# Input tiles transposed by DMAs from SBUF to SBUF instead of by TensorE

**Profiler page.** How to read it: one execution, slowest core, us unless ns; L and a number is a source line. 1 busy time by engine, 2 the same in 40 slices (tenths; PEclk the granted TensorE clock), 3 DMA queues, 4 the chain that set the end, 5 groups by cost and what they waited for, 6 DMA issues and landing times.

```text
span 1135.8 us, 17858 instructions; the slowest of 8 cores (1126.6 to 1135.8 us)
## 1 busy us (share of the span) xinstructions
PE 1049.5 (92%) x5490; PEld 506.8 (45%) x5490; DVE 619.4 (55%) x968; ACT 533.8 (47%) x709; POOL 152.2 (13%) x193
## 2 busy tenths in 40 slices
PE   4767899999989989999889999999999999999995
PEld 2333454544444445576334444444444444444442
DVE  2355536524432233786963655656565565656577
ACT  4441445657766767767795653222222222223243
POOL 1100103202020110563520210000000000000022
PEclk9888999999999999999889999999999999999999
DMA  8853624514231210641375331313131313122024
GB/s 275 280 152 101 215 77 124 141 47 132 84 108 54 77 39 24 172 131 57 93 225 203 95 130 38 112 38 111 38 112 38 111 39 110 50 99 69 7 112 185
DMA packets 57946, 122.23 MB, mean 108 GB/s; under 512 B 7136, under 2 KB 24160, under 8 KB 57312
## 3 DMA queue, kind: packets, MB, share of 16 engines
q1 hardware_dynamic: 57568, 121.05, 33.9%
q10 hardware_dynamic: 288, 0.06, 0.0%
HBM read 103.65 MB, written 17.37 MB: 107 GB/s over the span
## 4 chain that ended last, share of the span: by engine, by line
PE 78%; DVE 5%; issue 5%; ACT 4%; DMA 4%; SPq 2%; POOL 1%; DVEq 0%; ACTq 0%; POOLq 0%
PE ps_JB L745 18%; PE ps_SA L764 18%; PE ps_SA L579 10%; PE ps_JB L640 9%; PE ps_OB L602 7%; PE ps_SA L721 4%; PE ps_JB L635 3%; ACT sb_BIG L854 2%; PE ps_JB L602 2%; DMA sb_BIG<-x_loc 2%; PE ps_SA L640 1%; PE ps_TB L613 1%; ACT sb_BIG L925 1%; DVE sb_BIG L1281 1%; DMA h_scratch<-sb_BIG 1%
## 5 line engine op out<-in xcount | busy, mean ns | idle before, releaser
L854 ACT ACTIVATE sb_BIG<-ps_SA 128x1024 bf16<-128x1024 f32 (+1 forms) x288 | 279.3, 999 | 85.1 <-PE ps_SA L579 68.4
L764 PE MATMUL ps_SA<-sb_BIG 128*128 128x512 bf16 x1024 | 227.8, 379 | 3.8 <-DVE sb_BIG L1281 2.1
L745 PE MATMUL ps_JB<-sb_BIG 128*128 128x512 bf16 x1024 | 227.0, 379 | 0.9 <-ACT sb_BIG L897 0.9
L897 ACT ACTIVATE sb_BIG<-ps_JB 128x512 f32<-128x512 f32 x128 | 76.2, 596 | 299.8 <-PE ps_JB L745 297.0
L579 PE MATMUL ps_SA<-sb_BIG 80*128 80x512 bf16 (+3 forms) x640 | 178.2, 360 | 15.9 <-ACT sb_BIG L854 11.5
L1281 DVE TENSOR_TENSOR sb_BIG<-ps_SA,sb_BIG 128x1024 f32<-128x1024 f32 x128 | 156.6, 1223 | 52.9 <-PE ps_SA L764 52.7
L764 PEld LDWEIGHTS ps_SA<-sb_BIG 128*128 128x128 bf16 x1024 | 96.7, 98 | 129.4 <-issue 23.8
L745 PEld LDWEIGHTS ps_JB<-sb_BIG 128*128 128x128 bf16 x1024 | 100.0, 98 | 121.6 <-issue 1.8
L1233 DVE TENSOR_TENSOR sb_BIG<-sb_BIG 128x512 bf16<-128x512 f32 x128 | 88.3, 691 | 117.5 <-ACT sb_BIG L897 117.4
L602 PE MATMUL ps_OB<-sb_BIG 128*128 128x512 bf16 (+3 forms) x512 | 135.7, 356 | 8.2 <-DVE sb_BIG L1187 7.9
L640 PE MATMUL ps_JB<-sb_BIG 128*128 128x512 bf16 x544 | 139.5, 390 | 0.7 <-DVE sb_BIG L1120 0.7
(11 more groups left out here) (135 smaller groups left out, 1008.5 us busy)
## 6 DMA issues: line engine op xcount, KB each, us to landing
sb_BIG<-w_m SPq DMA_DIRECT2D x32, 1024.0 KB, 5.1
sb_BIG<-x_loc SPq DMA_DIRECT2D x48, 512.0 KB, 5.6
sb_BIG<-w_in SPq DMA_DIRECT2D x10, 1024.0 KB, 16.6
y<-sb_BIG SPq DMA_DIRECT2D x16, 512.0 KB, 2.6
sb_BIG<-r_scratch SPq DMA_DIRECT2D x16, 256.0 KB, 4.3
sb_BIG<-k_scratch SPq DMA_DIRECT2D x8, 512.0 KB, 4.8
sb_BIG<-wtap SPq DMA_DIRECT2D x8, 512.0 KB, 4.9
sb_BIG<-w_out SPq DMA_DIRECT2D x8, 512.0 KB, 6.0
```

What stands on the lines that cost most here:

```text
L745: ins = pe.matmul(JB[ft % 2][:], lhsT=W1B[fb % 2][:, k, ft * 128:(ft + 1) * 128], rhs=HN[:, k, 512 * tc:512 * (tc + 1)], start=(k == 0), s ...
L764: ins = pe.matmul(SA[ti % 2][:, half * 512:(half + 1) * 512], lhsT=FF[:, ii % 2, ft, 128 * ti:128 * (ti + 1)], rhs=W2B[:, fb % 2, ft, half ...
L854: a_exp.on(act.activation(out=PTb[:, wi % 3, 0:w], in_=SA[wi % 2][:, 0:w], func=AF.Exp, scale=0.125))
L897: a_rl.on(act.activation(out=rl[:, ft % 2, :], in_=JB[ft % 2][:], func=AF.Relu))
```

**Old kernel.**

| | us |
|---|---|
| median of 3 runs | 1139.94 |
| the runs | 1137.26, 1139.94, 1176.12 |
| profiled execution, its time | 1137.32 |
| profiled execution, span of the slowest core | 1135.8 |
| spans of the eight cores | 1126.6 to 1135.8 |
| TensorE busy | 1049.5 (92%) |
| VectorE busy | 619.4 (55%) |
| ScalarE busy | 533.8 (47%) |
| GpSimd busy | 152.2 (13%) |

**Task.**

```python
xn = rms_norm(h, g_mix_norm[l])
proj = xn @ w_in[l]
q, k, v, u = jnp.split(proj, [ATTN_WIDTH, 2 * ATTN_WIDTH, 3 * ATTN_WIDTH], axis=-1)
...
attn = moba_attention(q, k, to_heads(v))
conv = conformer_conv(u, b_glu[l], w_dw[l], b_dw[l], g_conv_ln[l], b_conv_ln[l])
mixed = jnp.concatenate([attn, conv], axis=-1)
h = h + mixed @ w_out[l]
hn = rms_norm(h, g_mlp_norm[l])
ff = jnp.square(jax.nn.relu(hn @ w_mlp_in[l]))
h = h + ff @ w_mlp_out[l]
...
return rms_norm(h, g_final)
```

**Change tried.** The twelve tiles of chunk 0 and of chunk 1's first group keep the TensorE transposes. From tile 12 on, `sc` writes the bf16 tile into the front of each half of the input tile's own buffer, and SyncE issues two transposing DMAs of 128 x 512 from there into `xnT`. The PSUM bank, the transposes and the copy fall away for these tiles. The load that reuses an input buffer waits for the transposing DMAs and stands one or two groups of the list later.

```diff
+NPE = 12
...
+        def xn_buf(j):
+
+            rows = xn[:, j % 2, :] if j < NPE else BIG[:, xrow_off[x_slot(j)] // 2: xrow_off[x_slot(j)] // 2 + 2048]
+            return rows.rearrange("p (a c) -> p a c", a=2)[:, :, 0:512]
...
+                G[min(g + 1 + lag, len(jobs))].append(("tr", j))
                 if x_next(j) is not None:
-                    G[g + 2].append(("ldx", x_next(j)))
-                G[min(g + 1 + lag, len(jobs))].append(("tr", j))
+                    G[min(g + 2 + lag, len(jobs))].append(("ldx", x_next(j)))
...
+        def wait_tr(eng, j):
+
+            if j < NPE:
+                wait_read(eng, ("tr", j))
+            else:
+                eng.wait_ge(d_tr[j % 4].h, 32 * ((j - NPE) // 4 + 1))
...
-                if kind == "tr":
+                if kind == "tr" and item[1] < NPE:
...
-                                wait_read(pe, ("tr", j))
+                                wait_tr(pe, j)
...
-                    if j >= 2:
+                    if 2 <= j < NPE:
                         dve.wait_ge(t_tr.h, j - 1)
-                    v_xn.on(dve.tensor_scalar(out=xn[:, j % 2, :], in0=x_buf(j), scalar1=rs, scalar2=None, op0=ALU.mult))
-                elif kind == "tr" and evac_engine(item) == "v":
+                    v_xn.on(dve.tensor_scalar(out=xn_buf(j), in0=x_buf(j).rearrange("p (a c) -> p a c", a=2), scalar1=rs, scalar2=None, op0=ALU.mult))
+                elif kind == "tr" and item[1] < NPE and evac_engine(item) == "v":
...
                     if x_use(j):
-                        sp.wait_ge(v_xn.h, max(i for i in range(j) if x_slot(i) == x_slot(j)) + 1)
+                        prev = max(i for i in range(j) if x_slot(i) == x_slot(j))
+                        if prev < NPE:
+                            sp.wait_ge(v_xn.h, prev + 1)
+                        else:
+                            wait_tr(sp, prev)
                     src = xh_tiles[i] if p == 8 else x_tiles[4 * chunk_of(p) + i]
                     d_x[x_slot(j)].on(sp.dma_start(out=x_buf(j), in_=src), 16)
+                elif kind == "tr" and item[1] >= NPE:
+                    j = item[1]
+                    p, i = TILE[j]
+                    sp.wait_ge(v_xn.h, j + 1)
+                    sp.wait_ge(t_proj.h, last_job[p - 2] + 1)
+                    for a in range(2):
+                        d_tr[j % 4].on(sp.dma_start_transpose(out=xnT[:, p % 2, 4 * a:4 * a + 4, 128 * i:128 * (i + 1)], in_=xn_buf(j)[:, a, :]), 16)
```

More of the change, by code:

```diff
@@ L196, in build_program @@
         hTt = cv.get([128, 2, 512], BF16)
-        xrow = [BIG[:, (off_VF + o) // 2:(off_VF + o) // 2 + 2048].bitcast(F32) for o in (4160, 8256, 20800, 24896, 12480, 29120)]
-        xrow += [xst[:, i, :] for i in range(3)]
+        xrow_off = [off_VF + o for o in (4160, 8256, 20800, 24896, 12480, 29120)] + [off_X + 4096 * i for i in range(3)]
+        xrow = [BIG[:, o // 2:o // 2 + 2048].bitcast(F32) for o in xrow_off]
         def x_slot(j):
@@ L259, in build_program @@
         d_w = [sem("d_w%d" % i) for i in range(10)]
+        d_tr = [sem("d_tr%d" % i) for i in range(4)]
+        d_hT = [sem("d_hT%d" % i) for i in range(4)]
         d_cs = [sem("d_cs%d" % i) for i in range(2)]
@@ L507, in build_program @@
                     n_job += 1
+                elif kind == "tr" and item[1] >= NPE:
+                    continue
                 elif kind == "tr":
@@ L612, in piece @@
                     for k in range(8):
-                        ins = pe.transpose(out=bf8(bank_of[item])[:, k, :], in_=xn[:, j % 2, k * 128:(k + 1) * 128], identity=ident[:])
+                        ins = pe.transpose(out=bf8(bank_of[item])[:, k, :], in_=xn_buf(j)[:, k // 4, k % 4 * 128:(k % 4 + 1) * 128], identity=ident[:])
                     t_tr.on(ins)
@@ L798, in piece @@
                     a_sq.on(act.activation(out=junk, in_=x_buf(j), func=AF.Square, accum_out=st4[:, 0, j % 4:j % 4 + 1]))
-                elif kind == "tr" and evac_engine(item) == "a":
+                elif kind == "tr" and item[1] < NPE and evac_engine(item) == "a":
                     evac_xT(act, item)
@@ L818, in piece @@
                             act.wait_ge(v_xn.h, 24)
+                            for j in range(20, 24):
+                                wait_tr(act, j)
                         a_ev.on(act.activation(out=V4[:, 4 * chunk_of(p) + idx, :, 0:64], in_=b.rearrange("p (h d) -> p h d", h=8), func=AF.Copy))
@@ L1043, in piece @@
                         dve.wait_ge(t_gate.h, 4)
-                        dve.wait_ge(t_tr.h, NT)
+                        for j in range(NT - 4, NT):
+                            wait_tr(dve, j)
                         for s_ in range(2):
@@ L1321, in piece @@
                         pool.wait_ge(v_xn.h, 24)
+                        for j in range(20, 24):
+                            wait_tr(pool, j)
                         p_vone.on(pool.memset(V65[:, 96:128, 64:65], 1.0))
```

**After the run.** Run time went up by 1.3%.

The changed kernel takes 1150.79 us (median of 4 runs, 1150.58 to 1153.59) against 1138.6 us before. One of the four runs before was a slow one (1176.12 us); the recorded ratio, from fast runs alone, is 1.0133, with a 95% interval of 1.0107 to 1.0159, while the plain medians divide to 1.0107. The change makes the kernel slower by about 1.3%, where a slight gain had been forecast; the loss is 12 to 15 us, by the measure taken. The profiled execution took 1150.58 us, its slowest core (core 2) 1149.0 us.

What follows compares the result with a forecast made beforehand. TensorE was taken to set the pace from about 165 to 430 us. The terms -13.4 - 1 + 6 + 4.5 gave about -4 us, so 1136 us, between 1121 and 1160.

Steps and rivals of the forecast that it cites:

- what TensorE saves: From about 165 to 430 us: 176 TensorE transposes removed, 13.4 us nearly all on the path; VectorE's copies buy almost nothing.
- the load of tile 31: Last chunk's fourth own tile, load at 314 us: starts 3.5 to 8 us later, costs about 6 us.
- the size of the late tiles: Three times the last of four tiles lands close to its first wide projection: 1 to 2 us each, 4.5 us together.
- its way to the other side: At chunk boundaries: transposing transfers at 10 us a tile, TensorE stands some 8 us each, about 1165 us; slower by over 2%: 0.14.
- 2.2 us of their own waits: Removed transposes' waits for VectorE on TensorE, 2.2 us; perhaps 1 us of it counted as gain.

**Why the prediction was wrong.**

**The outcome and its main cause.** The kernel became slower by 1.3% because work that TensorE needed arrived late: tiles that the DMAs had transposed, and an input tile loaded behind such transfers. (The time, 1150.79 us, lies inside the forecast range; the direction was wrong.) The largest part is tiles 12 to 15, the second chunk's own: TensorE stood 8.9 us for their transposing DMAs. With these four tiles alone put back on TensorE the kernel took 1140.66 us, a ratio of 1.0039 instead of 1.0133. The second part is the input load of tile 31: with one more input buffer and nothing else changed the ratio was 1.0078. With both taken care of (and tiles 16 to 19 back on TensorE too) the kernel with the other 14 tiles on the DMAs and the extra buffer came to 0.9960, slightly faster than before.

**Right in the trace, not shown in the time: what TensorE saves.** The forecast counted 13.4 us of TensorE transposes as gone, on the path, and VectorE's 15.1 us of copies as worth almost nothing. The trace after has no transposes of these tiles. That the time can be gained is not shown: 14 tiles on the DMAs, 8.5 us of TensorE time, with one late arrival of 2.1 us left, gave 0.4% (some 4.6 us) together with a fourth input buffer, and that buffer shortens a wait of the kernel before as well. No run gave the kernel before this buffer, so the share of the 14 tiles is open.

**Right: the load of tile 31.** It was forecast to start 3.5 to 8 us later and to cost about 6 us. It started 10.9 us later (325.28 against 314.35 us), part of which is the time lost before it. TensorE's wait for the exponential behind it went from 2.2 to 8.1 us, 5.9 us more, and taking the wait away with a fourth buffer gave about 6.3 us. The half clock behind the wait, told below, is not in the forecast's 6 us.

**Wrong: the size of the late tiles.** The forecast took 5 us for a tile's two transfers, by an input load that lands in 5.6 us, and from it 1 to 2 us of waiting at each of three group boundaries, where TensorE comes to the first projection that reads all four tiles of a group: 4.5 us together. The waits there were 8.9, 1.4 and 2.7 us, 13.0 in all, so the term failed at the first boundary. For one tile the 5 us hold: 1.25 us for the issue of the first transfer, 3.6 us for the second to land. But the time of one tile was not what counted. Tiles 12 to 15 were scaled between 119.9 and 126.5 us, and their eight transfers went one behind the other through one in-order queue, 1.25 us each, 10 us for the group, and the landing of the last. The first began at 120.8 us, the last was issued by 136.4, and TensorE came for all four tiles at 128.9. With an empty queue the last tile would have been there some 5 us after its scaling, a wait of about 2.5 us (an estimate from these rows); the rest is the pile-up in the queue, the wait told next included. At the third boundary the scalings were spread over 10 us (208.5 to 218.4), the pairs were issued 3.3 to 4 us apart, and the wait was 2.7 us. The forecast had seen four tiles in a row as its way to the other side, but only if a tile took 10 us; 2.5 us of issue a tile were enough. Its price for that way, about 1165 us, does not follow from its own terms either: 8 us at each of three boundaries in place of 4.5 us makes about 1155 us.

**Wrong: the queue's own order.** The new wait of a reload for its buffer's transposes was charged to that reload alone. It also held what stood behind it: from 127.7 to 130.7 us SyncE waited for tile 13 to land while tiles 14 and 15 were ready. With the reloads moved behind, TensorE's wait fell from 8.9 to 5.9 us; the time (ratio 1.0116, 1.0093 to 1.0138) did not move by more than its uncertainty.

**Left out: the clock after a wait.** The forecast priced waits by their length. While TensorE stood for 8.9 us, until 137.8 us, its granted clock fell, and from 135 to 140 us it was 0.50, the lower of its two levels (1.2 of 2.4 GHz); the first four matmuls of the projection took 1.86 us, where four others took 1.02 at the full clock just before the wait. Busy time times what the granted clock lacked to full speed, in stretches of 5 us, makes about 2.4 us lost behind that wait, 1.5 us behind the one at 225 us and 3.2 us behind the one at 334 us: 7 us in all. Not every wait had this behind it: the kernel before kept its full clock after one of 2.2 us (at 322.7 us).

**The sum by what was measured.** Gone: 13.4 us of transposes and 2.2 us of their own waits. Come: 13.0 us of waits for the DMAs, 5.9 us more behind the load of tile 31, 7 us of half clock. That makes about +10 us; the two profiled executions differ by 13.3 us (1150.58 and 1137.32). A wait for VectorE that both kernels have (2.8 us at 416 us, 2.4 us at 402 us before) had 2.9 us of lower clock behind it against 1.3 before, reckoned in the same way; some 1.5 us stay unassigned.

**The rival that fell.** If every transposing transfer had cost its share, four of 22 tiles put back would have brought 2 to 3 us; they brought about 10.7. Nor did the key loads suffer on the shared queue: TensorE's waits for them were 0.9 us in this part, against 1.8 us before.

The Trainium skill, "DMA: Bandwidth & Descriptors", section "Latency and other measured facts", gives 261 GB/s as effective bandwidth of a transposing DMA with a non-contiguous middle dimension, measured on one kernel; an estimate from that figure is 0.5 us for the 131,072 bytes of one transfer. The trace does not come near it: 1.25 us of issue and 3.6 us to land. Where eight such transfers were issued without a break, 1.32 us each, the DMA engines were busy 0.44 of the time in the mean (122 to 132 us of that trace), so it was the issues that set the pace there.

**What stays open.** How much all 22 tiles would give without any late arrival. Scaling tiles 12 to 15 earlier was tried for that; the first projection then no longer waited for the transposes, but the input load of tile 13 was not there yet, ScalarE waited 9.25 us for it, TensorE came 9.5 us late to its next work, and the time was 1150.83 us (ratio 1.0112). Why 14 tiles without the two large waits gave 0.4% where 0.7 to 1.0% was expected is settled only as far as the 2.1 us wait that remained, and the extra buffer's part in the 0.4% is open.

**What to carry to other kernels.**

When work moves from a busy engine to DMAs, price the group that falls due together, not one transfer: issues on the in-order queue times their number, plus the landing of the last, against the time from the data being ready to the first reader. Then read what else stands in that queue: a load that waits for a landing holds everything behind it. A wait on TensorE can cost more than its length: here the clock was down behind the waits of 8.9, 8.1 and 2.7 us, which cost another 3.2 us at the most; take it from the rows of the granted clock. And before a gain is put down to a change, give the kernel before the same repair: here the fourth buffer was never tried on it.

The Trainium skill, "DMA: Bandwidth & Descriptors", section "Silent corruption: two transposing streams in flight at once", says that transposes issued from two engines must not be in flight together. No run here shows it; by it the eight issues could not simply be split over two queues.

**What the runs showed of the hardware.**

- A transposing DMA of 128 x 512 bf16 from SBUF to SBUF held the SyncE queue 1.25 us (1.19 to 2.05), where most issues of plain DMAs in the same trace took 0.33 to 0.6 us. It landed 3.6 us after its issue began (2.3 to 6.3).
- It moved in small pieces. Between the two pages the packets under 512 bytes went from 7136 to 31072: 23936 more for 44 transfers, 544 each. The bytes grew from 122.23 to 127.99 MB, 0.131 MB each.
- Eight such transfers in a row, with nothing between, took 10.56 us to issue, 1.32 us each, and six in a row took 9.12 us in another run, so here they got no faster by standing together.
